# Conformer convolution: 31 diagonal matrices per feature strip replaced by banded matrices over eight token phases, with an exchange through HBM

### What does this kernel compute?

```python
D_MODEL = CF_WIDTH = 2048; CF_CONV = 31
proj = h @ w_in
z, xbc, dt, cf_a, cf_g = jnp.split(proj, [s1, s2, s3, s4], axis=-1)
...                                   # the scan (A) makes y from z, xbc, dt
u = cf_a * jax.nn.sigmoid(cf_g)
u, cf_buf = causal_dwconv(u, cf_buf0, cf_conv_w, cf_conv_b)   # y[t] = b + sum_i w[i] * u[t - 30 + i]
u = jax.nn.silu(layernorm(u, cf_ln_w, cf_ln_b))               # over the 2048 features
out = jnp.concatenate([y, u], axis=-1) @ w_out
```

### Which lines change?

Tokens are split by their index modulo 8 into eight phases. A matrix now has 16 features x 8 phases on its rows and on its columns: a convolution of 31 taps is then, for each group of 16 features, five banded matrices, one for each shift of 0 to 4 in units of eight tokens. A strip has eight groups, so 40 matmuls of 209 columns (129 for the prompt tokens, and 80 for the 16 sampled sequences, five to each). To get from features on partitions to features and phases on partitions, VectorE writes the product `u` by phases, SyncE writes it to HBM and reads it back (`u_write`, `u_read`); the result goes the same way (`v_write`, `v_read`). The convolved columns stay in order of phases until the swish behind LayerNorm, which puts them back with three instructions instead of one. GpSimd loads the taps of a strip and the state, and adds the new sampled tokens to the state's columns. The matrices are built by VectorE from 320 weights per partition. The sigmoid's 0.5 x + 0.5 moves from VectorE to ScalarE, the masking of `Bm` from GpSimd to ScalarE, some scan results change banks, the token tiles become multiples of eight, and the piece `p3` comes one point later. The last strip's convolution comes behind the last pieces of the scan.

```diff
-MB = (0, 394, 757, 1120)
+MB = (0, 392, 760, 1120)
...
+PH = 8
+MP = 132
+MU = NSEQ + MP
+MS = MU + 5 * NSEQ
+MO = 209
+MV = 129 + NSEQ
...
-        PIECES.append([("p1", _g, _c)] + ([("ml", _g, _q)] if _q < NSEQ else []))
-        PIECES.append([("p2", _g, _c)] + ([("sm", _g, _q)] if _q < NSEQ else []))
-        PIECES.append([("p3", _g, _c)] + ([("ml", _g, _q + 1)] if _q < NSEQ else []))
-        PIECES.append([("sm", _g, _q + 1)] if _q < NSEQ else [])
+        _more = _q < NSEQ
+        PIECES.append([("p1", _g, _c)] + ([("ml", _g, _q)] if _more else []))
+        PIECES.append([("p2", _g, _c)] + ([("sm", _g, _q)] if _more else []))
+        PIECES.append([("ml", _g, _q + 1)] if _more else [])
+        PIECES.append([("p3", _g, _c)] + ([("sm", _g, _q + 1)] if _more else []))
...
+    d_u = [nc.dram_tensor("d_u%d" % i, [PH * 128, MU], BF16, kind="Internal").ap() for i in range(2)]
+    d_v = [nc.dram_tensor("d_v%d" % i, [PH * 128, MV], BF16, kind="Internal").ap() for i in range(2)]
...
-    diag = RW.take(31 * 128, BF16).rearrange("p (i c) -> p i c", i=31)
+    band = RW.take(40 * 128, BF16).rearrange("p (j c) -> p j c", j=40)
+    wband = RW.take(320, BF16)
+    vph = RW.take(PH * MV, BF16).rearrange("p (g m) -> p g m", g=8)
...
-    u = [RF.take(1056 + 34 * NSEQ, BF16) for _ in range(2)]
+    uph = RF.take(PH * MU, BF16).rearrange("p (h m) -> p h m", h=PH)
+    ush = RF.take(8 * MS, BF16).rearrange("p (g m) -> p g m", g=8)
...
@@ TensorE @@
-                item_y(g, c, CH, 4)
+                item_y(g, c, CH, 5)
...
-                E.wait_ge(pool_wrote, ("Bm", n_))
+                E.wait_ge(act_wrote, ("Bm", n_))
                 E.wait_ge(dve_wrote, ("xws", g))
-                take(7, dve_wrote, ("h1", n_))
-                pe.matmul(pb[7][:, :], lhsT=Bm[c % 2][0:TS, :], rhs=xws[0:TS, :], start=True, stop=True).then_inc(*mm_done.post(("sst", n_)))
+                take(4, dve_wrote, ("h1", n_))
+                pe.matmul(pb[4][:, :], lhsT=Bm[c % 2][0:TS, :], rhs=xws[0:TS, :], start=True, stop=True).then_inc(*mm_done.post(("sst", n_)))
...
-            E.wait_ge(dve_wrote, ("diag", s))
+            E.wait_ge(dve_wrote, ("band", s))
+            E.wait_ge(ush_in, s)
+            E.wait_ge(pool_wrote, ("unew", s))
             for t in range(4):
                 key = ("cc", s, t)
                 take(BANK[key], act_wrote, key)
-                for i in range(31):
-                    if t < 3:
-                        rhs, n = u[s % 2][:, t * 342 + i:t * 342 + i + 342], 342
-                    else:
-                        rhs, n = seqs(u[s % 2][:, 1056:], 34)[:, :, i:i + 4], TS
-                    out = pb[BANK[key]][:, 0:n] if t < 3 else seqs(pb[BANK[key]][:, 0:n], 4)
-                    x = pe.matmul(out, lhsT=diag[:, i, :], rhs=rhs, start=(i == 0), stop=(i == 30))
+                for g in range(2 * t, 2 * t + 2):
+                    o = (g % 2) * MO
+                    for d in range(5):
+                        x = pe.matmul(pb[BANK[key]][:, o:o + MO], lhsT=band[:, 5 * g + d, :], rhs=ush[:, g, NSEQ + 3 - d:NSEQ + 3 - d + MO], start=(d == 0), stop=(d == 4))
                 x.then_inc(*mm_done.post(key))
-                point()
+                if s < NK - 1:
+                    point()
 
         for s in range(NK):
             wg, wa = weights(("in", 56 + s, 0, 16)), weights(("in", 40 + s, 0, 16))
             for t, (c0, n) in enumerate(main_tiles(0)):
                 last = t == 2
-                take(BANK[("cg", s, t)], act_wrote, ("sg", s, t))
+                take(BANK[("cg", s, t)], act_wrote, ("tanh", s, t))
                 gemm(("cg", s, t), n, wg, lambda k: hTm[:, k, c0:c0 + n], NK, *([("w", UNIT[("in", 56 + s, 0, 16)])] if last else []))
                 point()
                 take(BANK[("ca", s, t)], dve_wrote, ("u", s, t))
                 gemm(("ca", s, t), n, wa, lambda k: hTm[:, k, c0:c0 + n], NK, *([("w", UNIT[("in", 40 + s, 0, 16)])] if last else []))
                 point()
             if s > 0:
-                E.wait_ge(dve_wrote, ("u", s - 1, 2))
                 conv(s - 1)
-        E.wait_ge(dve_wrote, ("u", NK - 1, 2))
-        conv(NK - 1)
         for at in left:
             for p in at:
                 piece(*p)
+        conv(NK - 1)
...
-                        E.wait_ge(act_wrote, ("cc", k, 3))
+                        E.wait_ge(cf_in, k)
...
@@ ScalarE @@
+                if c == 0:
+                    E.wait_ge(act_wrote, ("Btoks", g))
+                if n_ > 1:
+                    E.wait_ge(mm_done, ("sst", n_ - 2))
+                act.activation(out=Bm[c % 2][0:TS, :], in_=Btoks[0:TS, :], func=AF.Identity, scale=sel[:, c:c + 1]).then_inc(*act_wrote.post(("Bm", n_)))
...
+            if s > 0:
+                E.wait_ge(vph_out, s - 1)
             for t in range(4):
                 E.wait_ge(mm_done, ("cc", s, t))
-                n, c0 = (342, t * 342) if t < 3 else (TS, 1026)
-                act.activation(out=mixcf[:, s, c0:c0 + n], in_=pb[BANK[("cc", s, t)]][:, 0:n], func=AF.Identity, bias=pcf[:, s, 31:32], scale=1.0).then_inc(*act_wrote.post(("cc", s, t)))
-                point()
+                b = pb[BANK[("cc", s, t)]]
+                for g in range(2 * t, 2 * t + 2):
+                    o = (g % 2) * MO
+                    act.activation(out=vph[:, g, 0:129], in_=b[:, o:o + 129], func=AF.Identity, bias=pcb[:, s, g:g + 1], scale=1.0)
+                    x = act.activation(out=vph[:, g, 129:MV].unsqueeze(2), in_=seqs(b[:, o + 133:o + 213], 5)[:, :, 0:1], func=AF.Identity, bias=pcb[:, s, g:g + 1], scale=1.0)
+                x.then_inc(*act_wrote.post(("cc", s, t)))
+                if s < NK - 1:
+                    point()
...
-                act.activation(out=sg[n_ % 2][:, 0:n], in_=pb[BANK[("cg", s, t)]][:, 0:n], func=AF.Tanh, scale=0.5).then_inc(*act_wrote.post(("sg", s, t)))
+                act.activation(out=sg[n_ % 2][:, 0:n], in_=pb[BANK[("cg", s, t)]][:, 0:n], func=AF.Tanh, scale=0.5).then_inc(*act_wrote.post(("tanh", s, t)))
+                E.wait_ge(act_wrote, ("tanh", s, t))
+                act.activation(out=sg[n_ % 2][:, 0:n], in_=sg[n_ % 2][:, 0:n], func=AF.Identity, scale=0.5, bias=halfb[:, 0:1]).then_inc(*act_wrote.post(("sg", s, t)))
...
+            E.wait_ge(cf_in, q)
             act.activation(out=lsq[q % 2], in_=mixcf[:, q, :], func=AF.Square).then_inc(*act_wrote.post(("lsq", q)))
 
         def norm_cf(q):
             E.wait_ge(dve_wrote, ("lnx", q))
-            act.activation(out=mixcf[:, q, :], in_=lnt[q % 2], func=AF.Silu, scale=pcf[:, q, 32:33], bias=pcf[:, q, 33:34]).then_inc(*act_wrote.post(("lnout", q)))
+            v = lnt[q % 2].rearrange("p (h m) -> p h m", h=PH)
+            for out, in_ in ((mixcf[:, q, 0:2].unsqueeze(2), v[:, 6:8, 0:1]), (mixcf[:, q, 2:1026].rearrange("p (m h) -> p h m", h=PH), v[:, :, 1:129]),
+                             (mixcf[:, q, 1026:NW].rearrange("p (q h) -> p h q", h=4), v[:, 4:8, 129:MV])):
+                x = act.activation(out=out, in_=in_, func=AF.Silu, scale=pcf[:, q, 0:1], bias=pcf[:, q, 1:2])
+            x.then_inc(*act_wrote.post(("lnout", q)))
...
@@ VectorE @@
-        def build_diag(s):
+        def build_band(s):
+            E.wait_ge(wband_in, s)
             if s > 0:
                 E.wait_ge(mm_done, ("cc", s - 1, 3))
-            dve.tensor_tensor(out=diag, in0=ident_b.unsqueeze(1).to_broadcast([128, 31, 128]), in1=pcf[:, s, 0:31].unsqueeze(2).to_broadcast([128, 31, 128]), op=ALU.mult).then_inc(*dve_wrote.post(("diag", s)))
-
+            dve.tensor_tensor(out=band.rearrange("p j (c h) -> p j c h", h=PH), in0=wband.rearrange("p (j h) -> p j h", h=PH).unsqueeze(2).to_broadcast([128, 40, 16, PH]),
+                              in1=same_b.unsqueeze(1).unsqueeze(3).to_broadcast([128, 40, 16, PH]), op=ALU.mult).then_inc(*dve_wrote.post(("band", s)))
+
+        dve.memset(uph[:, 0:4, 0:NSEQ], 0.0).then_inc(*dve_wrote.post("uph0"))
         for s in range(NK):
             if s > 0:
-                build_diag(s - 1)
+                build_band(s - 1)
             for t, (c0, n) in enumerate(main_tiles(0)):
                 point()
                 n_ = 3 * s + t
                 sig = sg[n_ % 2]
                 E.wait_ge(act_wrote, ("sg", s, t))
-                dve.tensor_scalar(out=sig[:, 0:n], in0=sig[:, 0:n], scalar1=0.5, scalar2=0.5, op0=ALU.mult, op1=ALU.add).then_inc(*dve_wrote.post(("sig", s, t)))
-                E.wait_ge(dve_wrote, ("sig", s, t))
                 E.wait_ge(mm_done, ("ca", s, t))
-                if t == 0 and s > 1:
-                    E.wait_ge(mm_done, ("cc", s - 2, 3))
+                if t == 0 and s > 0:
+                    E.wait_ge(uph_out, s - 1)
                 a = pb[BANK[("ca", s, t)]]
+                m0 = c0 // PH
                 if t < 2:
-                    dve.tensor_tensor(out=u[s % 2][:, c0:c0 + n], in0=a[:, 0:n], in1=sig[:, 0:n], op=ALU.mult).then_inc(*dve_wrote.post(("u", s, t)))
```

(171 more changed lines are left out.)

24 lines of the change are left out of this document (11 added, 13 removed).

### What did one profiled run look like?

One profiled execution on the slowest core, in us unless ns is written; L12 is line 12 of the kernel. 1 busy time (PEld: TensorE's weight loads), 2 busy tenths in 40 slices (PEclk: granted clock), 3 DMA queues, 4 the chain that ended last, 5 costly groups with the idle time before them and its releaser, 6 DMA issues.

```text
span 2538.3 us, 41748 instructions; the slowest of 8 cores (2520.8 to 2538.3 us)
## 1 busy us (share of the span) xinstructions
PE 2392.3 (94%) x15900; PEld 1495.4 (59%) x15900; DVE 1238.7 (49%) x1693; ACT 845.3 (33%) x1606; POOL 623.6 (25%) x798
## 2 busy tenths in 40 slices
PE   4899999899999999999779998999999999999995
PEld 2576555456555655556446665666666666666663
DVE  3687545554545555537833335644431134432456
ACT  3665545222222222226520002544420034420443
POOL 0000000554554545512221121110101011011223
PEclk9999999999999999999989999999999999999998
DMA  9553365342333332412245444444444544445913
GB/s 215 112 121 60 58 108 82 86 96 67 93 88 70 90 85 71 101 31 51 50 90 115 102 102 79 78 74 73 77 63 70 79 77 73 75 56 80 139 23 141
DMA packets 114085, 215.88 MB, mean 85 GB/s; under 512 B 26400, under 2 KB 63392, under 8 KB 113824
## 3 DMA queue, kind: packets, MB, share of 16 engines
q0 software_dynamic: 44496, 136.02, 32.5%
q1 hardware_dynamic: 69392, 77.18, 10.8%
HBM read 319.53 MB, written 33.04 MB: 139 GB/s over the span
## 4 chain that ended last, share of the span: by engine, by line
PE 85%; DVE 6%; DMA 3%; issue 3%; ACT 2%; POOL 1%; SPq 0%; DVEq 0%; ACTq 0%; POOLq 0%
PE pb L463 56%; PE pb L790 10%; PE pb L683 10%; DMA arena<-xT 1%; PE pb L810 1%; DVE work L1430 1%; DMA o_x<-work 1%; PE pb L623 1%; PE pb L620 1%; POOL work L1685 1%; PE pb L656 1%; DVE arena L1516 1%; PE pb L660 1%; DVE work L1266 1%; PE pb L610 1%
## 5 line engine op out<-in xcount | busy, mean ns | idle before, releaser
L463 PE MATMUL pb<-arena,wsl 128*128 128x363 bf16 (+5 forms) x10080 | 1609.2, 322 | 63.3 <-DMA wsl<-w_in 13.9
L463 PEld LDWEIGHTS pb<-arena,wsl 128*128 128x128 bf16 x10080 | 987.4, 99 | 661.7 <-issue 103.8
L1266 DVE SCALAR_TENSOR_TENSOR work<-work,prm_s 128x1120 f32<-128x1120 bf16 (+2 forms) x304 | 415.8, 1370 | 465.1 <-ACT work L1157 327.2
L790 PE MATMUL pb<-arena,wsl 128*128 128x363 bf16 (+1 forms) x1728 | 266.9, 318 | 0.5 <-DVE arena L1506 0.5
L683 PE MATMUL pb<-arena,work 128*128 128x342 bf16 (+1 forms) x1984 | 249.3, 284 | 5.5 <-DVE work L1378 5.5
L790 PEld LDWEIGHTS pb<-arena,wsl 128*128 128x128 bf16 x1728 | 168.9, 98 | 98.1 <-issue 0.8
L1141 ACT CAST work<-pb 128x364 bf16<-128x364 f32 (+1 forms) x172 | 79.0, 463 | 420.3 <-PE pb L463 404.9
L683 PEld LDWEIGHTS pb<-arena,work 128*128 128x128 bf16 x1984 | 163.1, 98 | 85.8 <-issue 11.9
L1491 DVE TENSOR_TENSOR arena<-arena,pb 128x362 f32<-128x362 f32 (+2 forms) x144 | 75.1, 531 | 228.1 <-PE pb L790 203.6
L1547 POOL DMA_DIRECT2D wsl<-w_up x86 | 45.5, 529 | 490.2 <-PE pb L463 455.2
L1600 POOL TENSOR_TENSOR work<-work,arena 128x512 f32<-128x512 f32 x64 | 76.2, 1190 | 219.9 <-ACT work L1027 197.9
(11 more groups left out here) (212 smaller groups left out, 2151.6 us busy)
## 6 DMA issues: line engine op xcount, KB each, us to landing
wsl<-w_in POOLq DMA_DIRECT2D x92, 512.0 KB, 6.2
wsl<-w_up POOLq DMA_DIRECT2D x86, 512.0 KB, 5.3
work<-st_ssm SPq DMA_DIRECT2D x64, 256.0 KB, 3.3
o_sssm<-work SPq DMA_DIRECT2D x64, 256.0 KB, 2.2
wsl<-w_out POOLq DMA_DIRECT2D x32, 512.0 KB, 6.3
wsl<-w_down POOLq DMA_DIRECT2D x32, 352.0 KB, 4.4
arena<-xT SPq DMA_DIRECT2D x20, 448.0 KB, 8.1
arena<-xT SPq DMA_DIRECT2D x16, 545.0 KB, 3.6
```

What stands on the lines that cost most here:

```text
L463: x = pe.matmul(pb[bank][:, 0:n], lhsT=w[:, k, :], rhs=rhs(k), start=(first and k == 0), stop=(last and k == nk - 1))
L790: x = pe.matmul(pb[b][:, 0:n], lhsT=w[:, k, :], rhs=gv[:, half * nb + k, a:a + n], start=(half == 0 and k == 0), stop=(half == 1 and k == ...
L1266: x = dve.scalar_tensor_tensor(out=dst[:, 0:n], in0=src[:, i:i + n], scalar=w[:, i:i + 1], in1=dst[:, 0:n], op0=ALU.mult, op1=ALU.add)
```

### How long did it take before?

| what | value |
|---|---|
| time, median of 3 runs | 2534.93 us (2533.44 to 2535.9) |
| the profiled execution's own time | 2539.47 us |
| its span on the slowest core | 2538.3 us (cores from 2520.8) |
| TensorE busy | 2392.3 us (94%) |
| VectorE, ScalarE, GpSimd busy | 1238.7, 845.3, 623.6 us |
| TensorE in the chain that ended last | 85% |
| granted TensorE clock, mean of a core | 0.977 to 0.983 |
| DMA in all | 215.88 MB |

### Faster or slower?

The edit cost 1.2% of the run time.

| | before | after |
|---|---|---|
| time, undisturbed runs | 2533.4 to 2538.1 us | 2566.1 and 2567.7 us |
| ratio, 95% interval | | 1.0122 (1.0105 to 1.0139) |
| span of the profiled execution | 2538.3 us | 2566.7 us |
| strips: first tanh of the gate to first z matmul | 673.8 us | 652.5 us |
| z stage: first z matmul to first matmul of the output projection | 160.7 us | 217.4 us |

The kernel is 1.2% slower. (Executions with a lower clock on one die are left out, which is why the changed kernel has two times.) The four stretches of the span add up: 2.4 us less ahead of the strips, 21.3 us less in them, 56.7 us more in the z stage, and 4.6 us less behind it make the 28.4 us by which the span grew.

A forecast was written before the change was run, and what follows sets the result against it. TensorE was taken as the bound where the change acts, busy 608 of 620 us. From 2535 us, 185 less for the convolution, 22 more for waits and 8 more for LayerNorm and swish gave 2380 us, range 2350 to 2422 us.

The forecast's parts named there:

- LayerNorm and its swish: Behind the strips: LayerNorm over 1160 instead of 1090 columns and three strided swish instructions for one add about 8 us.
- The saving on the convolution: In the strips on TensorE: 640 matmuls of 209 columns at 101 ns, 65 us, replace 249.4 us; 185 us less.
- New waits in the strips: In the strips: shorter gaps for the scan's pieces between the matmuls and a longer band build cost TensorE 22 us.
- VectorE at 77%: In the strips: VectorE near 337 / 435 = 77% busy in a stage of about 435 us.
- VectorE's y_off step of the scan: In the strips: TensorE already waits 10.9 us for this step, and a longer band build delays it.
- The exchange through HBM hides: In the strips: the write and read through HBM have a strip's time to land and cost nothing.
- The other side: If the exchange does not hide, 12 us in each of 16 strips take back 192 us: about 2542 us; slower 0.03.

### Why was the prediction wrong?

The forecast was 2380 us: 185 us less for the convolution, 22 us more for new waits, 8 us more for LayerNorm and its swish. Measured were 2566 us, 31 more than the 2535 before. The main cause of the outcome: the change saved TensorE 161 us of convolution, but new waits and the slower clock behind them took back 140 of these in the same stage, and a swish written in steps of 16 bytes, with the two small instructions beside it, cost 54 us in the next one. With that swish alone put back to one contiguous instruction (the tokens left in order of phases), the kernel took 2515 to 2520 us instead of 2566, and was faster than the 2535 us before.

**The saving on the convolution: right in kind, 24 us too large.** The prediction took 640 matmuls at 101 ns, 65 us, and a saving of 185 us. They took 88.5 us, 138 ns each, so 161 us were saved. The price was that of an engine at full clock, and the first of the four groups of a strip begins behind a wait. Two groups of ten in one strip of the kernel after, in order of time:

```profile
818.32 1.91 PE L710 MATMUL pb<-arena,work 128*128 128x209 bf16 x10 [3.29 <-POOL arena L1670]
...
825.63 1.07 PE L710 MATMUL pb<-arena,work 128*128 128x209 bf16 x10
```

Behind 3.29 us of waiting the ten took 1.91 us, at a granted clock of 0.50, the lower level (1.2 GHz); 7 us later, with the engine busy, 1.07 us at 1.00, the upper one (2.4 GHz), about what the prediction had taken for ten. Not every wait cost as much: of the fifteen groups of ten that begin behind such a wait eight took 1.91 us, the others 1.06 to 1.70 us. The granted clock of the whole stage fell from 0.97 to 0.86. The Trainium skill, page "TensorE: Matmul & The Clock Gate", Part 1, says that the hardware watches how busy the engine is and halves its clock when it is not; the trace agrees (1.91 against 1.07 us).

**New waits in the strips, put at 22 us: the step that failed first.** TensorE's idle time in the strips rose from 21.1 to 128.7 us, by 107.6 us. The prediction had added up busy time (VectorE at 77%) and looked for the wait at VectorE's y_off step of the scan, which a longer build would delay; that wait fell, from 10.9 to 3.3 us. The largest wait, 72 us, 4.5 us in each of 16 strips, was for an instruction of 0.54 us that the prediction didn't price at all: GpSimd's addition of the new tokens. It was queued behind the sixth piece of the scan, whose multiply waits for ScalarE's copy of the state (GpSimd waited for that copy 210 us in the strips), while TensorE wanted to convolve right after its own share of that piece. With this addition moved ahead of the fifth piece (and u read earlier, which alone left the stage at 652 us) the wait fell from 69 to 18 us and the stage from 652 to 602 us; the swish, altered in the same kernel, runs behind this stage. The builds of the bands, 6.0 us each on VectorE, have a part in it: with 15 of 16 left out, together with the loads of their taps and GpSimd's 50 us of waiting for a build ahead of such a load, the stage fell by 45 us. Both changes together gave 71 us, so they overlap; once the addition was moved, leaving out the builds gave 21 us on the slowest cores and 4 us by the median of the eight. The idle time has a price beyond itself: the matmuls other than the convolution, the same work in the same number, went from 652.7 - 249.4 = 403.3 us to 523.8 - 88.5 = 435.3 us, 32 us more, at the lower clock. The stage's sum: 161 us saved, 108 us of idle time and 32 us of slower matmuls paid, 21 us left.

**The exchange through HBM hides: nearly right.** The prediction put it at nothing. With 15 of 16 exchanges of u left out, the strips were only 17 us shorter, and the wait ahead of the convolution was still 59 us. The exchange shows in the last strip, where GpSimd waited 16.9 us for the read of u and TensorE 8.0 us for GpSimd, and once the addition comes early: then GpSimd waits for that read in six strips, 59.0 us in all.

**LayerNorm and its swish, put at 8 us: the step that turned the sign.** The z stage went from 160.7 to 217.4 us, 56.7 us. The prediction priced the swish by its number of columns and two more instructions, and no row stood behind the 8 us. But the large part writes 1024 bf16 values with a step of 16 bytes, and took 4.92 us where 1090 contiguous ones had taken 1.30 us; the stage was already one in which TensorE waited on ScalarE (17.1 us for the gate's swish before the change, the two lines below, and 61.4 us after it), so nearly all of it showed: two such swishes for one strip of z held TensorE for up to 7.1 us at a time. Contiguous again, over 1160 columns, it took 1.36 us, and the stage 163.2 us; the swish in three parts is thus worth 54 us, the longer LayerNorm and the exchange of the last strip together about 2.5 us. The Trainium skill, page "SBUF — State Buffer", section "Door 1: The DMA port swizzle", describes lines of 16 bytes and a penalty for each access that comes to a new one; the trace agrees in kind (4.92 against 1.30 us). With the step moved to the reads, 580 bytes between f32 values, and the writes contiguous, the same 1024 columns took 2.15 us, and the stage, with the two small instructions still there, 178.3 us: the runs tell the side of the writes from that of the reads, and the writes were dearer. TensorE's waits for the gate's swish in the kernel before (in all, times, longest):

```profile
PE pb L463 <- ACT work L1085: 11.3, 5, 2.9
...
PE pb L463 <- ACT arena L1085: 5.8, 3, 2.9
```

**The other side, named as 2542 us by an exchange that does not hide: near the time by luck, wrong in its cause.** Its 12 us for each strip stand on no row, and its sum, 2535 - 185 + 192, leaves out the 22 and the 8 us of the forecast; with them it is 2572 us. What failed to hide was in the main not the transfers but the small instruction behind them, and the order of a loop.

Left open: what sets the pace of the strips with the addition moved and the bands built once, where TensorE waits 42 us for the scan's copy of the state at a stage of 581 us and GpSimd 68 us for the read of u; and how the builds of the bands, GpSimd's waits for them and the order of its queue share the 71 us.

### What carries over to other kernels?

When work leaves the engine that sets the end, go through every instruction that the new path puts between two of its matmuls, however short, and ask what stands ahead of it in its own engine's queue: 0.54 us on GpSimd cost 72 us of TensorE, and moving it two pieces ahead returned 50 us. A reordering of columns belongs on the side where its step is cheapest, and the number of columns doesn't give its price, nor do the bytes between values alone: on ScalarE 4.92 us written in steps of 16 bytes, 2.15 us read in steps of 580 bytes, both over 1024 columns, and 1.36 us contiguous over 1160. Idle time on TensorE is to be priced with the slower matmuls behind it, here 32 us and a part of the convolution's price beside 108 us of idle time.

### What did the runs show of the hardware?

A build of a table by GpSimd (L1619), 1.70 us as a rule, took 6.95 us where it started 0.32 us behind the start of VectorE's build of a band, and ended 1.56 us behind its end, about its own length. This happened at four of the 16 builds. VectorE's build took 5.71 us there and 5.48 us where GpSimd had nothing under way; where it started 0.31 us behind an instruction of GpSimd's of 1.3 us, it was VectorE's that grew, to 6.33 us. One of the four in the kernel after:

```profile
993.79 5.71 DVE L1427 TENSOR_TENSOR work<-work,cmb 128x5120 bf16<-128x5120 bf16 x1
```

```profile
994.11 6.95 POOL L1619 TENSOR_TENSOR work<-dAl,cmb 114x912 bf16<-114x912 bf16 x1
```

5.71 + 1.70 - 0.32 = 7.09 us is about the length that GpSimd's would have if it did nothing until VectorE was done. The Trainium skill, page "SBUF — State Buffer", section "SBUF: two separate sides", says that an instruction of VectorE with two inputs in SBUF and one of GpSimd that reads SBUF exclude each other for the whole instruction; the trace agrees with it (6.95 against 1.70 us). No run took this cost by itself: it goes with the builds, four times 5.25 us of GpSimd's time in the strips.
